# Split weights for the three branch products of a hybrid mixer, and the fourth tile of its depthwise convolution on GpSimd

### What does this kernel compute?

```python
def first_block(x, ...):                      # DEPTH = 2 layers, then a second block of 2 layers
    for l in range(DEPTH):
        x = x + 0.5 * swiglu(rms_norm(x, ffn1_norm[l]), ffn1_w1[l], ffn1_w2[l])
        x = x + hybrid_mixer(rms_norm(x, mix_norm[l]), positions, w_in[l], b_in[l], ...)
        x = x + 0.5 * swiglu(rms_norm(x, ffn2_norm[l]), ffn2_w1[l], ffn2_w2[l])
# hybrid_mixer, three branches, each of width 512, then 1024:
#   A: gated linear recurrence       -> y_a @ lru_w_out
#   B: attention with latent keys    -> y_b @ mla_w_o
#   C: gate, causal depthwise convolution of 31 taps over 512 channels,
#      layer norm over the channels, silu -> y_c @ conv_w_out + bias
# each branch output is multiplied by its own sigmoid gate (1024 wide), summed, and multiplied by w_out
```

### What does the change do?

The weights of A, B and C are now split whole (12 blocks a unit where there were 8 split and 4 plain), and the branch products are split products. So each branch output gets a high part (ScalarE) and a low part (VectorE): `xa` in one piece at `uv`, the attention output at each `V`, the convolution's silu tile by tile. The fourth tile of the convolution leaves VectorE: GpSimd does each tap as a product with a column into a scratch tile and an addition. VectorE takes tiles 0 and 1 in turn, then tile 2 alone, and its portions in A and B shrink from 4 and 5 taps to 3 and 2.

```diff
-PARTED1 = [dict(lr=0, uq=0, uk=0, A=8, B=8, C=8).get(u[0], n) for u, n in zip(UNIT_ORDER1, MIX1_UNITS)]
+PARTED1 = [dict(lr=0, uq=0, uk=0).get(u[0], n) for u, n in zip(UNIT_ORDER1, MIX1_UNITS)]
...
+        def convolve_last(pool, l):
+
+            pool.wait_ge(*glu3_ready(l, 1))
+            pool.tensor_scalar(conv[:, 3], glu[:, 3, 0:T], col("dw_w", 3 * CONV_TAPS), col("dw_b", 3), ALU.mult, ALU.add)
+            pool.tensor_scalar(y_b[:, 1], glu[:, 3, 1:1 + T], col("dw_w", 3 * CONV_TAPS + 1), None, ALU.mult)
+            for j in range(1, CONV_TAPS):
+                pool.drain()
+                if j + 1 < CONV_TAPS:
+                    pool.tensor_scalar(y_b[:, (j + 1) % 2], glu[:, 3, j + 1:j + 1 + T], col("dw_w", 3 * CONV_TAPS + j + 1), None, ALU.mult)
+                last = pool.tensor_tensor(conv[:, 3], conv[:, 3], y_b[:, j % 2], ALU.add)
+            last.then_inc(conv3_ready.sem, 1)
...
                         pe.wait_ge(*conv_ready(l, 1))
+                        pe.wait_ge(*conv3_ready(l, 1))
...
                     for k in range(4):
-                        y = dict(A=xa, B=o1, C=conv)[kind][:, k]
-                        last = whole_product(pe, out[:, T:2 * T], s, k, y, k == 0, k == 3)
+                        if i == 0 and kind == "C":
+                            pe.wait_ge(*cv_split(l, k + 1))
+                        last = product(pe, out[:, T:2 * T], s, KT + k, y_hi[:, k], y_lo[:, k], k == 0, k == 3)
...
+                    if i == 0:
+                        act.wait_ge(*ya_made(l, 1))
+                        act.activation(ya_hi[:], xa[:], ACT.Copy).then_inc(ya_hi_made.sem, 1)
...
-                    act.activation(o1[:, i], out[:, 0:T], ACT.Copy).then_inc(work.freed_sem(g), 1)
+                    act.activation(o1_hi[:, i], out[:, 0:T], ACT.Copy).then_inc(o1_hi_made.sem, 1)
...
                     for t in range(4):
-                        last = act.activation(conv[:, t], conv[:, t], ACT.Silu, scale=col("ln_g", t), bias=col("ln_b", t))
-                    last.then_inc(cv_made.sem, 1)
+                        act.activation(xa[:, t], conv[:, t], ACT.Silu, scale=col("ln_g", t), bias=col("ln_b", t))
+                        act.drain()
+                        act.activation(o1_hi[:, t], xa[:, t], ACT.Copy).then_inc(cv_hi_made.sem, 1)
...
-        TAPS_AT = {("pb", 0): 6, ("pb", 1): 2, "li": 14, "pc": 4, "uq": 2, "uk": 1, "uv": 1, "S": 2, "A": 4, "B": 5}
+        TAPS_AT = {("pb", 0): 6, ("pb", 1): 2, "li": 14, "pc": 4, "uq": 2, "uk": 1, "uv": 1, "S": 2, "A": 3, "B": 2}
...
-                for pair, j in ((pair, j) for pair in range(2) for j in range(CONV_TAPS)):
+                for tiles, j in ((tiles, j) for tiles in ((0, 1), (2,)) for j in range(CONV_TAPS)):
                     dve.drain()
-                    for t in range(2 * pair, 2 * pair + 2):
+                    for t in tiles:
...
+                    if i == 3:
+                        dve.drain().then_inc(glu3_ready.sem, 1)
...
+                elif kind == "V":
+                    dve.wait_ge(*o1_hi_made(l, i + 1))
+                    dve.tensor_tensor(o1_lo[:, i], out[:, 0:T], o1_hi[:, i].bitcast(F32), ALU.subtract).then_inc(work.freed_sem(g), 1)
...
+                    for t in range(4):
+                        dve.wait_ge(*cv_hi_made(l, t + 1))
+                        dve.tensor_tensor(o1_lo[:, t], xa[:, t], o1_hi[:, t].bitcast(F32), ALU.subtract).then_inc(cv_split.sem, 1)
```

More of the change, by code:

```diff
@@ L119 @@
 EVAC1.insert(EVAC1.index(("pc", 2)), ("stat_lat", 0))
-FREER = dict(pb="a", pc="v", pa="a", stat_lat="a", uq="v", uk="a", uv="a", lr="a", li="a", S="v", T="a", V="a",
+FREER = dict(pb="a", pc="v", pa="a", stat_lat="a", uq="v", uk="a", uv="a", lr="a", li="a", S="v", T="a", V="v",
              A="v", C="a", B="v", O="v", stat_mu="v", stat_ln="a", stat="a", up="v", down="v") | {("pa", 0): "v", ("pa", 1): "v"}
@@ L386, in build @@
                 w_lat = sbuf("w_lat", [P, (12 + LAT_BLOCKS) * P], F32, early)
-            o1 = sbuf("o1", [P, 4, T], F32, phase)
-            sbuf("rest", [P, T + (12 + LAT_BLOCKS) * P], F32, phase)
+            sbuf("before_o1", [P, 56], F32, phase)
+            o1_hi = sbuf("o1_hi", [P, 4, T], F32R, phase)
+            o1_lo = sbuf("o1_lo", [P, 4, T], F32R, phase)
+            sbuf("rest", [P, (12 + LAT_BLOCKS) * P - 3 * T - 56], F32, phase)
             pad_r = sbuf("pad_r", [P, 4, T + LRU_TAPS - 1], F32, phase)
-            gelu = sbuf("gelu", [P, 4, T], F32, phase)
+            sbuf("before_ya", [P, 40], F32, phase)
+            with ExitStack() as early:
+                gelu = sbuf("gelu", [P, 4, T], F32, early)
+            ya_lo = sbuf("ya_lo", [P, 4, T], F32R, phase)
             xa = sbuf("xa", [P, 4, T], F32, phase)
             a_t = sbuf("a_t", [P, 4, T], F32, phase)
-            i_g = sbuf("i_g", [P, 4, T], F32, phase)
+            with ExitStack() as early:
+                i_g = sbuf("i_g", [P, 4, T], F32, early)
+            ya_hi = sbuf("ya_hi", [P, 4, T], F32R, phase)
             w_whole = sbuf("w_whole", [P, SPLIT_SLOTS * 4 * P], F32, phase)
@@ L551, in build @@
         ya_made = signal("ya_made", 1)
+        ya_hi_made = signal("ya_hi_made", 1)
+        ya_split = signal("ya_split", 1)
+        o1_hi_made = signal("o1_hi_made", 4)
         conv_ready = signal("conv_ready", 1)
+        glu3_ready = signal("glu3_ready", 1)
+        conv3_ready = signal("conv3_ready", 1)
         centred = signal("centred", 1)
@@ L556, in build @@
         ln_made = signal("ln_made", 1)
-        cv_made = signal("cv_made", 1)
+        cv_hi_made = signal("cv_hi_made", 4)
+        cv_split = signal("cv_split", 4)
         gate_ready = signal("gate_ready", 16)
@@ L1211, in mixer1_pe @@
                         product(pe, out[:, 0:T], s, k, h_hi[:, k], h_lo[:, k], k == 0, k == KT - 1)
-                    if i == 0:
-                        pe.wait_ge(*(ya_made(l, 1) if kind == "A" else cv_made(l, 1) if kind == "C" else work.taken(l, ("V", 3))))
+                    if i == 0 and kind == "A":
+                        pe.wait_ge(*ya_split(l, 1))
+                    if i == 0 and kind == "B":
+                        pe.wait_ge(*work.taken(l, ("V", 3)))
+                    y_hi, y_lo = (ya_hi, ya_lo) if kind == "A" else (o1_hi, o1_lo)
                     for k in range(4):
-                        y = dict(A=xa, B=o1, C=conv)[kind][:, k]
-                        last = whole_product(pe, out[:, T:2 * T], s, k, y, k == 0, k == 3)
+                        if i == 0 and kind == "C":
+                            pe.wait_ge(*cv_split(l, k + 1))
+                        last = product(pe, out[:, T:2 * T], s, KT + k, y_hi[:, k], y_lo[:, k], k == 0, k == 3)
                 elif kind == "O":
@@ L1424, in taps @@
                             last = dve.scalar_tensor_tensor(conv[:, t], glu[:, t, j:j + T], w, conv[:, t], ALU.mult, ALU.add)
-                        if j == CONV_TAPS - 1 and t == 3:
+                        if j == CONV_TAPS - 1 and t == 2:
                             last.then_inc(conv_ready.sem, 1)
@@ L1533, in mixer1_dve @@
                     convolve(TAPS_AT[kind])
+                    if g == ("uv", 1):
+                        dve.wait_ge(*ya_hi_made(l, 1))
+                        dve.tensor_tensor(ya_lo[:], xa[:], ya_hi[:].bitcast(F32), ALU.subtract).then_inc(ya_split.sem, 1)
                 elif kind == "S":
@@ L2343, in _ @@
                 scale_x(pool, n1, l, 2)
+                convolve_last(pool, l)
                 sum_squares(pool, n1, l, 2 * KT + 1)
```

### Where does the old version spend its time?

How to read it: one execution, slowest core, us unless ns; L and a number is a source line. 1 busy time by engine, 2 the same in 40 slices (tenths; PEclk the granted TensorE clock), 3 DMA queues, 4 the chain that set the end, 5 groups by cost and what they waited for, 6 DMA issues and landing times.

```text
span 2013.3 us, 39381 instructions
## 1 busy us (share of the span) xinstructions
PE 1900.4 (94%) x15240; PEld 1821.7 (90%) x15240; DVE 1378.7 (68%) x1946; ACT 1146.2 (57%) x1815; POOL 161.2 (8%) x185
## 2 busy tenths in 40 slices
PE   7998999999999999989999999888899998889998
PEld 7998988999999999978999999867799987678997
DVE  5664798666655665788666756855799478548963
ACT  5543586565445544586455445665676557556753
POOL 1054100010000000100000001100200111002000
PEclk9999999999999999999999999988999999889999
DMA  5554453455545555443455555431355544313643
GB/s 216 207 189 156 156 173 126 144 197 188 202 164 198 206 172 190 170 162 121 152 187 203 198 182 172 153 126 63 109 196 185 200 147 144 105 63 128 228 164 107
DMA packets 53532, 329.79 MB, mean 164 GB/s; under 512 B 5936, under 2 KB 6704, under 8 KB 27952
## 3 DMA queue, kind: packets, MB, share of 16 engines
q1 hardware_dynamic: 53424, 328.34, 47.0%
HBM read 327.27 MB, written 1.05 MB: 163 GB/s over the span
## 4 chain that ended last, share of the span: by engine, by line
PE 62%; DVE 13%; issue 9%; ACT 6%; DVEq 4%; DMA 3%; POOLq 3%; POOL 1%; ACTq 0%; SPq 0%
PE bank L705 16%; PE bank L707 16%; PE bank L706 15%; DVE w_lo L684 5%; PE bank L758 4%; DMA raw<-in_w 3%; ACT w_hi L645 3%; PE bank L729 1%; PE bank L1722 1%; DVEq L1960 1%; PE bank L1724 1%; PE bank L1723 1%; DVE x L2018 1%; PE bank L720 1%; PE bank L722 1%
## 5 line engine op out<-in xcount | busy, mean ns | idle before, releaser
L684 DVE TENSOR_TENSOR w_lo<-raw,w_hi 128x2048 fp32r<-128x2048 f32 (+3 forms) x348 | 673.5, 1938 | 346.1 <-ACT w_hi L645 329.0
L705 PE MATMUL bank<-h_hi,w_hi 128*128 128x256 f32 x2704 | 763.4, 282 | 9.6 <-DVE scaled L2114 4.2
L707 PE MATMUL bank<-h_hi,w_lo 128*128 128x256 f32 x2704 | 751.1, 278 | 0.0
L706 PE MATMUL bank<-h_lo,w_hi 128*128 128x256 f32 x2704 | 750.9, 278 | 0.0
L645 ACT ACTIVATE w_hi<-raw 128x2048 fp32r<-128x2048 f32 (+2 forms) x346 | 560.4, 1625 | 148.8 <-DMA raw<-in_w 137.7
L705 PEld LDWEIGHTS bank<-h_hi,w_hi 128*128 128x128 f32 x2704 | 508.3, 188 | 17.1 <-issue 10.5
L707 PEld LDWEIGHTS bank<-h_hi,w_lo 128*128 128x128 f32 x2704 | 510.3, 189 | 0.0
L706 PEld LDWEIGHTS bank<-h_lo,w_hi 128*128 128x128 f32 x2704 | 508.0, 188 | 1.2
L705 PE MATMUL bank<-hid_hi,w_hi 128*128 128x256 f32 x1056 | 294.6, 279 | 5.2 <-DVE w_lo L684 5.2
L706 PE MATMUL bank<-hid_lo,w_hi 128*128 128x256 f32 x1056 | 294.4, 279 | 0.0
L707 PE MATMUL bank<-hid_hi,w_lo 128*128 128x256 f32 x1056 | 294.4, 279 | 0.0
(11 more groups left out here) (345 smaller groups left out, 2853.8 us busy)
## 6 DMA issues: line engine op xcount, KB each, us to landing
raw<-in_w SPq DMA_DIRECT2D x198, 1024.0 KB, 4.8
raw<-in_w SPq DMA_DIRECT2D x96, 704.0 KB, 4.1
raw<-in_w SPq DMA_DIRECT2D x52, 768.0 KB, 4.2
raw<-in_w SPq DMA_DIRECT2D x8, 512.0 KB, 3.7
raw<-in_w SPq DMA_DIRECT2D x4, 576.0 KB, 3.7
x<-in_x SPq DMA_DIRECT2D x1, 1024.0 KB, 4.9
out<-x SPq DMA_DIRECT2D x4, 256.0 KB, 2.4
const<-in_const SPq DMA_DIRECT2D x1, 548.0 KB, 5.8
```

What stands on the lines that cost most here:

```text
L684: dve.tensor_tensor(w_lo[:, s % SPLIT_SLOTS, 0:n], raw[:, s % RAW_SLOTS, 0:n], w_hi[:, s % SPLIT_SLOTS, 0:n].bitcast(F32), ALU.subtract).t ...
L705: pe.matmul(out, hi, x_hi, start=start, stop=False, skip_group_check=skip)
L706: pe.matmul(out, hi, x_lo, start=False, stop=False, skip_group_check=skip)
L707: return pe.matmul(out, lo, x_hi, start=False, stop=stop, skip_group_check=skip)
```

### How fast was the old version?

| | |
|---|---|
| median of 3 runs | 2023.96 us (2018.01 to 2025.17) |
| the profiled execution's own time, and its span | 2015.06 us, 2013.3 us |
| granted TensorE clock, mean | 0.978 |
| busy: PE, DVE, ACT, POOL | 1900.4, 1378.7, 1146.2, 161.2 us |
| taps on DVE (L1424), 240 in number | 106.3 us, 481 ns each |
| one tensor_tensor 128x256 on POOL (L854), and a tensor_scalar (L2162) | 970 ns each |
| stretch 350 to 380 us (units of B): PE, DVE, ACT busy | 28.86, 25.77, 13.61 us |
| stretch 302.2 to 307.7 us (one unit of A with one attention head): PE, DVE, ACT busy | 5.50, 4.79, 4.80 us |

### What happened to the run time?

Slower: a run takes 2.0% more time than it did.

| | before | after |
|---|---|---|
| median | 2020.99 us (4 runs, 2005.12 to 2025.17) | 2063.27 us (4 runs, 2050.86 to 2068.38) |
| ratio after to before | | 1.0199, 95% interval 1.0151 to 1.0247 |
| span of the profiled execution | 2013.3 us | 2063.9 us |
| busy PE, DVE, ACT, POOL | 1900.4, 1378.7, 1146.2, 161.2 us | 1916.3, 1413.2, 1146.0, 285.5 us |

A forecast was written before the change was run, and what follows sets the result against it. TensorE was taken to set the pace in A, B and C. Gains of 17.3 and 2.3 us less costs of 4 and 7 left about 9 us gained: 2015 us, 2003 to 2034 in 8 cases of 10.

The forecast's parts named there:

- TensorE's gain of 0.36 us a unit: In A, B and C, four split products take 1.37 us where plain ones took 1.73; 48 units give 17.3 us.
- VectorE about even, slightly worse in A: Per layer VectorE loses 31 taps (15 us) but gets longer low parts 24 times and nine new ones: about even.
- The delay between GpSimd and VectorE: In the fourth tile's taps the engines hold each other up: 35 us added to GpSimd's chain, 6 to 8 us cost in two layers.
- The strongest way to the other side: Each of GpSimd's 61 instructions waits for a whole low part; chain 110 us, mean stands 20 us in both layers, time about 2048.
- The fourth tile's removal as relief: In the convolution VectorE loses 31 taps a layer, 15 us; the last tap's 1.14 us wait before the mean goes, 2.3 in two layers.
- C's fourth unit late: ScalarE makes the silu's high parts ahead of that unit's weights, so it comes some 2 us late, 4 in all.

### Why was the prediction wrong?

**The main cause.** The kernel became slower since GpSimd's additions hold VectorE up, and with the change VectorE, not TensorE, sets the pace in A. The mixer stretch from the convolution's last gate to the last sum of the output product took 164.8 us a layer before and 181.6 after, 33.6 more in two. With 60 of GpSimd's tap instructions a layer left out, and everything on the other engines kept, it fell to 171.3 us, 20.7 less in two, and the time from 2063 to 2026; the part of that fall which lies outside the mixers is not explained. The other 12.9 us stay with GpSimd idle: VectorE's own new load and what follows from it. Part of what follows is a lower granted TensorE clock (1.00 in the mixers before, 0.96 after, 0.98 with GpSimd idle), which fell where TensorE had waited; its share was not measured.

**TensorE's gain of 0.36 us a unit: right as a price, wrong as a sum.** I took four plain products at 1.73 us, four split ones at 1.37, and counted the difference 48 times, 17.3 us. B shows the price: 4.08 us a unit for 4.47. But it counts only where TensorE is last. With 30 more taps left out of the split kernel and 60 out of the plain one, so that VectorE had time in both, the stretch took 162.5 us with split and 163.5 with plain products: 1.9 us in two layers, not 17.3 (the medians, 2009.3 and 2014.9, differ by 5.6, and their intervals overlap). With only GpSimd's instructions left out, so 94 taps a layer on VectorE, the split kernel was slower than before, by 0.4% (0.1 to 0.7).

**"VectorE about even, slightly worse in A": the first step that failed.** I summed what it loses and gains over the layer, and let TensorE set the pace everywhere. In A it had been busy 4.79 of 5.50 us, and its work there grew: a low part of 1.75 us for 1.22, the low parts of the attention output, and taps of a single tile. Those stood 0.56 us apart with a drain (a wait for the last one's end) between each two, where two tiles in turn stood 0.48 apart on average. So A, from its first merge to its last, went from 39.9 to 43.3 us with GpSimd idle, and with 30 taps fewer on VectorE to 36.1. The limit moves to VectorE even with GpSimd idle, and its delays then lengthen A.

**The delay between GpSimd and VectorE: seen, and charged to the wrong engine.** From one addition that had taken 2.55 us beside a low part I added 35 us to GpSimd's own chain, let it end just behind the time at which the channel mean needs it, and put 6 to 8 us on all of this. GpSimd ended 38 us before the mean, after 70 us in all, not 91. The cost ran the other way, and it was 20.7 us where I had 6 to 8: in A a tap took 627 ns for 484 and a low part 2013 for 1752. The strongest way to the other side that I named, the mean standing 20 us for GpSimd, came nearest in time (2048) and had the wrong mechanism; the trace shows no wait for GpSimd there.

**It is GpSimd's additions, with their second input, that cost.** With the 30 additions a layer replaced by scalings of one input the stretch fell to 172.0 us, 9.6 of the 10.3 that leaving all out gave (part of either may have come through TensorE's clock, which was 0.99 here). An addition held a low part that started in its first 0.2 us to 2.28 to 2.32 us for 1.75. A scaling held VectorE for a shorter time: a low part that started 0.16 us behind its start took 1.93, one that started 0.48 behind kept its 1.75. GpSimd waits for VectorE in either case (2.25 and 2.23 us for 0.85 and 0.92). By the Trainium skill, page "SBUF — State Buffer", section "Who interferes with whom", a VectorE instruction with two SBUF inputs contends with a GpSimd instruction that reads SBUF. By its section "SBUF: two separate sides" whichever of the two starts first has the shared pair of ports for the whole instruction. The trace agrees that both engines wait, and that a scaling can hold VectorE too. It does not agree on the length: a low part that started 0.48 us into a scaling of 0.85 us was not held at all, and the measurement decides.

**The fourth tile's removal as relief: wrong in sign.** I counted the 31 taps a layer as time that VectorE gets back. With the tile moved to GpSimd and the products left plain, VectorE had 62 taps less in two layers and the kernel took 2040.8 us, 1.0% more than before (0.7 to 1.3). With the split products and all taps on VectorE it took 2044.9 us, 1.6% more (0.9 to 2.2); there the mean waited 6.3 us for the last tap. The two halves of the change each cost time alone. Beside the split products the move did relieve B, 30.8 us for 38.8 from first to last merge, but A took 50.9 for 44.5, and the whole stretch 181.6 for 178.7 (the times are 2063 and 2045 us).

**C's fourth unit late: right in kind, too small.** I put 2 us a layer on weights of that unit that ScalarE makes late. C took 26.8 us for 26.3, where seven steps of 0.36 should have saved 2.5. Not one unit came late but every other one: ScalarE's bias, a high part of 1.5 us and a low part of 1.76 follow each other, and TensorE waits for them (2.3 us in all in the first layer), so that two units take 8.8 us where B's take 8.2. With 31 taps fewer on VectorE and GpSimd idle, C and the steps behind it still lost 1.9 us a layer against plain products. Another 3.0 us, which my sum did not have, were lost ahead of the first softmax, where VectorE makes the low part of the whole recurrence output (1.22 us) and three longer weight parts.

### What carries over to other kernels?

Before work is moved to GpSimd beside a busy VectorE, count the meetings of two-input instructions as time of both engines, and put it on the one that is nearer to the path: here the mixers took 19 us less once 60 additions had a single input, and none of that had appeared as a wait for GpSimd. A shorter product is worth what its stage leaves after the other engines' new work: sum VectorE's load stage by stage, not over the layer. An engine that is 87% busy in a stage, as VectorE was in A, has little room: here 0.53 us more for each weight's low part, new low parts and the drains of a single tile made it the limit.

### What did the runs show of the hardware beside that?

The same half unit of the down projection of the feed-forward layers (66 split matmuls, nothing awaited) ran at two paces, at a granted clock of 1.00 in both. In the run with GpSimd's instructions left out the sums into `x` stood 7.5 us apart ahead of the first mixer and 7.8 behind the second (timeline of DVE):

```profile
143.08 0.42 DVE L1048 SCALAR_TENSOR_TENSOR x<-bank,x 128x256 f32 x1 [0.82 <-PE bank L720]
150.57 0.42 DVE L1048 SCALAR_TENSOR_TENSOR x<-bank,x 128x256 f32 x1 [0.69 <-PE bank L720]
...
1209.76 0.42 DVE L1048 SCALAR_TENSOR_TENSOR x<-bank,x 128x256 f32 x1 [0.97 <-PE bank L720]
1217.55 0.42 DVE L1048 SCALAR_TENSOR_TENSOR x<-bank,x 128x256 f32 x1 [0.98 <-PE bank L720]
```

In the second place the profiles of the changed kernel and of the tile on GpSimd alone had 7.8 too, those of the kernel before and the four others 7.5 (7.1 to 7.6 in the kernel before). It goes the other way too: between the mixers, around 600 us, the kernel before had 7.8 and the changed one 7.5. What sets the pace stays open. It is one reason why the profiled spans of before and after differ by 50.6 us where the mixers differ by 33.6 and the medians by 42, and it may be why leaving GpSimd's instructions out gave 37 us in the medians for 20.7 in the mixers. It is also why the starts of rows in a stage say more here than one whole time.
